# The first 35 microseconds of a two-block transformer kernel: a transpose cut in two, the first panel's matmul passes in another order, and row work moved between weight splits

## What was changed

- norm_g and c get a semaphore each. norm_g is transposed by itself as soon as it has landed; c (with norm_g a second time) is transposed behind the first group of x, into another bank, and copied by a second DVE instruction.
- ACT makes aT_hi of group 0 and splits w0 before it turns to c.
- The first six chunks run by operand (`chunk_by_parts`): all a_hi * w_hi passes of both tiles, then a_lo * w_hi, then a_hi * w_lo, each with its own wait. Before, all twelve waited for w_lo. Groups 1, 2 and 3 of x stand inside chunks 0 and 1, between the first and the second pass.
- ACT: the columns of groups 4 to 7 stand behind the splits of w3 to w6, each followed by one of the four squares of x; the last two squares stood behind the split of w8.
- DVE: the columns of groups 4 to 7 stand behind the splits of w3 to w6; `mean` stands behind the split of w7, and the second ada piece behind it (it stood behind the split of w6). Tile 0 is evicted ahead of the split of w9, tile 1 ahead of the split of w10; both stood ahead of the split of w10.

```diff
-        COLUMNS = ((0, 1), (2, 3), (4,), (5,), (6,), (7,), (), ())
+        BEHIND_SPLIT = (4, 5, 6, 7)
...
             act.wait_ge(par_ready, 1)
+            columns_hi(0, aT_hi, *norm)
+            split()
+            act.wait_ge(c_ready, 1)
             nc.scalar.activation(silu_c[:], col[:, C_C:C_C + KT], ACT.Exp, scale=-1.0).then_inc(silu_ready, 1)
...
             for slot in range(SLOTS):
-                if slot >= 2:
-                    for j in COLUMNS[slot]:
-                        columns_hi(j, aT_hi, *norm)
                 split()
-                if slot < 2:
-                    x_square(slot, 0)
+                if slot < 4:
+                    columns_hi(BEHIND_SPLIT[slot], aT_hi, *norm)
+                    x_square(slot % 2, slot // 2)
+                if slot == 3:
+                    act.nop().then_inc(var_ready, 1)
                 if slot == 5:
-                    for s in range(ST):
-                        x_square(s, 1)
-                    act.nop().then_inc(var_ready, 1)
                     root(0)
...
             for slot in range(SLOTS):
-                if slot >= 2:
-                    for j in COLUMNS[slot]:
-                        columns_lo(j, aT_lo, aT_hi, norm)
-                if slot == SLOTS - 1:
-                    scaled_out(lambda s: QKV_B[:, s, 0:PANEL])
+                if slot >= SLOTS - ST:
+                    scaled_out(lambda s: QKV_B[:, s, 0:PANEL], [slot - (SLOTS - ST)])
                 split()
-                if slot == 5:
+                if slot < 4:
+                    columns_lo(BEHIND_SPLIT[slot], aT_lo, aT_hi, norm)
+                if slot == 4:
                     mean(0, [D], 2)
-                if slot in (1, 3, 5, 7):
-                    ada(ADA_1, (1, 3, 5, 7).index(slot), 0)
                 if slot == 5:
                     inverse_rms(0)
+                if slot in (1, 4, 5, 7):
+                    ada(ADA_1, (1, 4, 5, 7).index(slot), 0)
...
+            def chunk_by_parts(slot, ahead):
...
+                pe.wait_ge(aT_hi_ready, slot + 1)
+                pe.wait_ge(hi_ready, ready)
+                for s in range(ST):
...
+                    for k in range(2):
+                        pe.matmul(PS[:, s, :], aT_hi[:, 2 * slot + k, s * P:(s + 1) * P], wh[:, k, :],
+                                  start=slot == 0 and k == 0, stop=False)
+                for j in ahead:
+                    x_group(j)
+                pe.wait_ge(aT_ready, base + slot + 1)
...
+                pe.wait_ge(lo_ready, ready)
...
+            for slot in range(SLOTS - 2):
+                if slot == 1:
+                    pe.wait_ge(c_ready, 1)
+                chunk_by_parts(slot, ((1,), (2, 3), (), (), (), ())[slot])
+                for j in ((), (4,), (5,), (6,), (7,), ())[slot]:
+                    x_group(j)
+            for slot in range(SLOTS - 2, SLOTS):
                 pe.wait_ge(aT_ready, base + slot + 1)
                 chunk(slot, KT)
-                for j in ((2, 3), (4,), (5,), (6,), (7,), (), (), ())[slot]:
-                    x_group(j)
```

More of the change, by code:

```diff
@@ L245, in block_kernel @@
         norm_landed, par_landed, misc_landed = sem("norm_landed"), sem("par_landed"), sem("misc_landed")
+        c_landed, c_T, c_ready = sem("c_landed"), sem("c_T"), sem("c_ready")
         norm_T = sem("norm_T")
@@ L730, in split @@
                 nc.scalar.activation(part_of(w_hi, m, width), part_of(raw, m, width), ACT.Copy).then_inc(hi_ready, 1)
-            for at, src in ((C_NORM, norm_g), (C_C, c_2)):
-                act.dma_start(PARAM[at:at + KT, 0, :], src.rearrange("a (r n) -> (a r) n", n=P)).then_inc(norm_landed, 16)
+            for at, src, done in ((C_NORM, norm_g, norm_landed), (C_C, c_2, c_landed)):
+                act.dma_start(PARAM[at:at + KT, 0, :], src.rearrange("a (r n) -> (a r) n", n=P)).then_inc(done, 16)
             give(act, "qkT_full", "pT_full", "sb_qkT", "sb_w_done")
@@ L909, in _ @@
             act.wait_ge(par_ready, 1)
-            nc.scalar.activation(silu_c[:], col[:, C_C:C_C + KT], ACT.Exp, scale=-1.0).then_inc(silu_ready, 1)
             columns_hi(0, aT_hi, *norm)
             split()
+            act.wait_ge(c_ready, 1)
+            nc.scalar.activation(silu_c[:], col[:, C_C:C_C + KT], ACT.Exp, scale=-1.0).then_inc(silu_ready, 1)
             columns_hi(1, aT_hi, *norm)
             split()
+            columns_hi(2, aT_hi, *norm)
             split()
-            columns_hi(2, aT_hi, *norm)
             columns_hi(3, aT_hi, *norm)
             for slot in range(SLOTS):
-                if slot >= 2:
-                    for j in COLUMNS[slot]:
-                        columns_hi(j, aT_hi, *norm)
                 split()
-                if slot < 2:
-                    x_square(slot, 0)
+                if slot < 4:
[3 more added lines that the diff above has]
+                    act.nop().then_inc(var_ready, 1)
                 if slot == 5:
-                    for s in range(ST):
-                        x_square(s, 1)
-                    act.nop().then_inc(var_ready, 1)
                     root(0)
@@ L1325, in copy_out, with scaled_out @@
                     nc.vector.tensor_copy(d, PS[:, s, 0:d.shape[-1]]).then_inc(acc_free[s], 1)
-            def scaled_out(dst):
-                for s in range(ST):
+            def scaled_out(dst, rows=range(ST)):
+                for s in rows:
                     products(s)
@@ L1561, in _ @@
             dve.wait_ge(norm_T, 1)
-            nc.vector.tensor_copy(col[:, 0:2 * KT], PS[:, 6, 0:2 * KT]).then_inc(par_ready, 1)
+            nc.vector.tensor_copy(col[:, 0:KT], PS[:, 6, 0:KT]).then_inc(par_ready, 1)
+            dve.wait_ge(c_T, 1)
+            nc.vector.tensor_copy(col[:, KT:2 * KT], PS[:, 5, KT:2 * KT]).then_inc(c_ready, 1)
             def g1(slot, kt):
@@ L1588, in _ @@
             split()
+            columns_lo(2, aT_lo, aT_hi, norm)
             split()
-            columns_lo(2, aT_lo, aT_hi, norm)
             columns_lo(3, aT_lo, aT_hi, norm)
@@ L2321, in _ @@
             keep_busy(6, B_O)
-            pe.wait_ge(norm_landed, 32)
-            pe.transpose(PS[:, 6, 0:2 * KT], PARAM[0:2 * KT, 0, :], ident[0:2 * KT, 0:2 * KT]).then_inc(norm_T, 1)
+            pe.wait_ge(norm_landed, 16)
+            pe.transpose(PS[:, 6, 0:KT], PARAM[0:KT, 0, :], ident[0:KT, 0:KT]).then_inc(norm_T, 1)
             base = T.ready(aT_ready, 8) - 8
             x_group(0)
[L2326 to L2329, removed]
+            pe.wait_ge(c_landed, 16)
@@ new lines, in _ @@
+            pe.transpose(PS[:, 5, 0:2 * KT], PARAM[0:2 * KT, 0, :], ident[0:2 * KT, 0:2 * KT]).then_inc(c_T, 1)
+            keep_busy(6, B_O)
+            def chunk_by_parts(slot, ahead):
+                m = n[0] % RING
+                n[0] += 1
+                ready = T.ready(lo_ready)
+                wh, wl = [t[:, m, :].rearrange("p (k n) -> p k n", k=2) for t in (w_hi, w_lo)]
+                pe.wait_ge(aT_hi_ready, slot + 1)
+                pe.wait_ge(hi_ready, ready)
+                for s in range(ST):
+                    if slot == 0:
+                        pe.wait_ge(acc_free[s], T.free(acc_free[s]))
+                    for k in range(2):
[4 more added lines that the diff above has]
+                pe.wait_ge(aT_ready, base + slot + 1)
+                for s in range(ST):
+                    for k in range(2):
+                        pe.matmul(PS[:, s, :], aT_lo[:, 2 * slot + k, s * P:(s + 1) * P], wh[:, k, :], start=False,
+                                  stop=False)
+                pe.wait_ge(lo_ready, ready)
+                for s in range(ST):
+                    for k in range(2):
+                        mm = pe.matmul(PS[:, s, :], aT_hi[:, 2 * slot + k, s * P:(s + 1) * P], wl[:, k, :], start=False,
+                                       stop=False)
+                mm.then_inc(chunk_used, 1)
```

## The computation

```python
def first_block(x, norm_g, w_in, ...):
    h = rms_norm(x, norm_g[0])                       # 256 x 2048
    proj = jnp.einsum('bsd,de->bse', h, w_in[0])     # 2048 x 8192
    qa, ka, va, ga, qb, kb, vb, gb = jnp.split(proj, splits, axis=-1)
    ...
def second_block(x, c, w_ada, b_ada, ...):
    c_act = jax.nn.silu(c)
    mod = (c_act @ w_ada[0] + b_ada[0])[:, None, :]  # 2048 x 12288, one row
    ...
```

## Where the time went without the edit

| | |
|---|---|
| median of three runs | 1899.86 us (1898.36 to 1901.44) |
| profiled execution | 1898.73 us, span of its trace 1897.0 us |
| PE busy | 1885.4 us |
| DVE busy | 1364.8 us |
| ACT busy | 1038.1 us |
| granted TensorE clock | 1.00 throughout |

### Its profile

One profiled execution on the slowest core, in us unless ns is written; L12 is line 12 of the kernel. 1 busy time (PEld: TensorE's weight loads), 2 busy tenths in 40 slices (PEclk: granted clock), 3 DMA queues, 4 the chain that ended last, 5 costly groups with the idle time before them and its releaser, 6 DMA issues.

```text
span 1897.0 us, 29931 instructions
## 1 busy us (share of the span) xinstructions
PE 1885.4 (99%) x9921; PEld 1601.8 (84%) x9921; DVE 1364.8 (72%) x1890; ACT 1038.1 (55%) x1689; POOL 101.7 (5%) x168
## 2 busy tenths in 40 slices
PE   9999999999999999999999999999999999999998
PEld 7888888888889988888888789888888888888886
DVE  7777777887867556678778877877777766655545
ACT  6545446564545544457654445666556666544444
POOL 3000001000000112212100000000000000000000
PEclk9999999999999999999999999999999999999999
DMA  8887777797776654476678885777777766565553
GB/s 298 287 311 262 252 265 268 262 358 270 276 266 228 235 166 132 135 225 201 215 253 289 296 305 167 250 238 232 232 238 237 232 199 188 161 207 190 194 195 137
DMA packets 233226, 443.53 MB, mean 234 GB/s; under 512 B 14363, under 2 KB 108197, under 8 KB 232000
## 3 DMA queue, kind: packets, MB, share of 16 engines
q1 hardware_dynamic: 229840, 428.27, 68.0%
q0 software_dynamic: 3248, 14.29, 2.4%
q10 hardware_dynamic: 64, 0.02, 0.0%
HBM read 438.28 MB, written 4.24 MB: 233 GB/s over the span
## 4 chain that ended last, share of the span: by engine, by line
PE 97%; DMA 1%; ACT 1%; DVE 0%; issue 0%; SPq 0%; ACTq 0%; DVEq 0%
PE PS L2094 56%; PE PS L2596 17%; PE PS L2600 8%; PE PS L2475 3%; PE PS L2485 2%; DMA raw<-in_w_in 1%; PE PS L2254 1%; PE PS L2263 1%; PE PS L2273 1%; PE PS L2274 1%; PE PS L2158 1%; PE PS L2271 1%; PE PS L2241 1%; PE PS L2243 1%; PE PS L2149 0%; PE PS L2230 0%
## 5 line engine op out<-in xcount | busy, mean ns | idle before, releaser
L2094 PE MATMUL PS<-w_hi,aT 128*128 128x512 f32 (+1 forms) x3232 | 1033.6, 394 | 1.6 <-issue 0.8
L1291 DVE TENSOR_TENSOR w_lo<-raw,w_hi 128x1024 fp32r<-128x1024 f32 (+2 forms) x624 | 754.4, 1214 | 384.9 <-ACT w_hi L730 377.8
L730 ACT ACTIVATE w_hi<-raw 128x1024 fp32r<-128x1024 f32 (+2 forms) x624 | 651.0, 1047 | 559.7 <-PE PS L2094 320.9
L2094 PEld LDWEIGHTS PS<-w_hi,aT 128*128 128x128 f32 x3232 | 605.7, 188 | 131.0 <-issue 5.4
L2094 PE MATMUL PS<-w_lo,aT 128*128 128x512 f32 (+1 forms) x1616 | 626.8, 388 | 0.0
L2596 PE MATMUL PS<-aT,w_hi 128*128 128x512 f32 x1376 | 432.8, 396 | 0.0
L2094 PEld LDWEIGHTS PS<-w_lo,aT 128*128 128x128 f32 x1616 | 304.0, 188 | 58.6 <-issue 0.2
L2600 PEld LDWEIGHTS PS<-aT,w_lo 128*128 128x128 f32 x1376 | 258.5, 188 | 61.1
L2600 PE MATMUL PS<-aT,w_lo 128*128 128x256 f32 x1376 | 270.3, 278 | 0.0
L1349 DVE SCALAR_TENSOR_TENSOR arena<-ada_raw,silu_c,arena 128x1024 f32<-128x1024 f32 x192 | 245.9, 1281 | 28.4 <-DMA ada_raw<-in_w_ada 28.0
L2596 PEld LDWEIGHTS PS<-aT,w_hi 128*128 128x128 f32 x1376 | 209.5, 189 | 0.5 <-issue 0.5
(11 more groups left out here) (283 smaller groups left out, 1439.3 us busy)
## 6 DMA issues: line engine op xcount, KB each, us to landing
raw<-in_w_in SPq DMA_DIRECT2D x248, 512.0 KB, 4.4
ada_raw<-in_w_ada SPq DMA_DIRECT2D x192, 512.0 KB, 4.8
raw<-in_w_up SPq DMA_DIRECT2D x176, 512.0 KB, 3.6
raw<-in_w_down SPq DMA_DIRECT2D x88, 512.0 KB, 4.1
raw<-in_w_out SPq DMA_DIRECT2D x32, 512.0 KB, 5.7
raw<-in_w_o SPq DMA_DIRECT2D x32, 512.0 KB, 6.0
raw<-in_w_uq SPq DMA_DIRECT2D x24, 384.0 KB, 3.4
raw<-in_w_ukv SPq DMA_DIRECT2D x16, 512.0 KB, 4.9
```

The costliest lines, as they stand in the source:

```text
L730: nc.scalar.activation(part_of(w_hi, m, width), part_of(raw, m, width), ACT.Copy).then_inc(hi_ready, 1)
L1291: nc.vector.tensor_tensor(part_of(w_lo, m, width), part_of(raw, m, width), part_of(w_hi, m, width).bitcast(F32), ALU.subtract).then_inc(lo ...
L2094: mm = pe.matmul(dst, l, r, start=first and j == 0, stop=last and j == 2)
```

## On the chip

Run time stayed within half a per cent, up by 0.28%.

The changed kernel takes **1903.79 us** (median of 20 runs, 1901.9 to 1906.36) against 1898.36 us before (20 runs on the same chips, 1897.79 to 1901.44): a ratio of **1.0028**, 95% interval 1.0022 to 1.0034, so 5.4 us slower. The time lies in the predicted range; it is above the likeliest case (1902.3), and in the place of the second rival (1903.7 to 1906.4). The profiled execution took 1903.51 us, with a span of 1901.6.

The account below looks back on a forecast made before the run. PE, busy 99%, was taken as the bound: its train restarts 2.4 us later behind late w9, with start and clock at zero. 1898.73 + 2.4 = 1901.1, for the median 1902.3; range 1899.2 to 1905.0.

Parts of the forecast that it names:

- the predicted range: Whole kernel: the measured time would lie between 1899.2 and 1905.0 us.
- the likeliest case: Whole kernel: 1902.3 us, by itself 1901.2 to 1903.6, with a chance of 62%.
- the second rival: The clock falls in PE's pause in chunk 8: 3.8 to 6.5 us slower in all, 1903.7 to 1906.4; chance 15%.
- The chain through ACT, DVE and SP: Head: late split of w7 delays the second ada piece, SP's fourth ada issue and w9; PE's train 2.4 us later.
- The squares: ACT: one square ahead of w6's split, one ahead of w7's, 1.16 us each; split of w7 at 28.52, before 26.94.
- The start worth nothing: Start of the head: chunk 0 begins some 3 us ahead of 10.05, but this adds zero to the time.
- Tile 0's eviction: Ahead of chunk 8: no longer waits for w9's split, so PE begins chunk 8 some 1.15 us ahead of before.
- "No new wait" behind the pause: Chunks 9 to 11 on PE: no further wait and no time regained; w11's w_lo near 46.9, wanted at 47.7.
- The clock: PE's gap in chunk 8: a gap of 3.5 us costs nothing more, the granted clock staying at 1.00.
- the sum: Whole kernel: profiled execution's 1898.73 + 2.4 = 1901.1, and for the median 1902.3.
- The sign named for it: Behind the gap in chunk 8: matmuls taking twice their time would show the prediction wrong.
- The base: Median of the kernel before that the forecast started from: 1899.86 us, with three runs shown.

Follow-up runs that it names:

- run 1: Changed kernel with the second ada piece put back behind the split of w6 on DVE: 1899.36 us, ratio 1.0005.
- run 5: Kernel before with only the second ada piece moved behind the split of w7 on DVE: 1901.09 us, ratio 1.0015.
- run 10: Changed kernel with only SP's order altered, w9 and w10 issued ahead of the fourth ada piece: 1899.34 us, ratio 1.0004.
- run 7: Changed kernel with the last two squares of x, and the mean after them, back behind the split of w8: 1900.67 us, ratio 1.0009.
- run 6: Kernel before with the change's start alone (norm_g by itself, w0 split ahead of c, six chunks by operand): 1898.60 us, ratio 1.0001.
- run 2: Changed kernel with both tiles evicted ahead of the split of w9: 1902.18 us, ratio 1.0021.
- run 3: Changed kernel with the second ada piece behind the split of w6 and both tiles evicted ahead of the split of w9: 1900.57 us, ratio 1.0009.
- run 8: Changed kernel with run 3's two corrections, and SP issuing w9 and w10 ahead of the fourth ada piece: 1897.93 us, ratio 0.9999.
- run 4: Changed kernel with 13 extra identity transposes on PE between the two halves of chunk 8: 1901.85 us, ratio 1.0020.

## Review

### Why the prediction was right, and where not

- **The chain through ACT, DVE and SP**: right step by step. Split of w7 at 28.89 (predicted 28.52), second ada piece used from 31.39 (31.06), ada issue 32.71 (32.36), w9 landed 37.95 (37.76), PE back at 41.01 (40.89). Runs 1, 5 and 10 show that it is the cause: undoing either end of it takes back some 4.4 us, and the ada line alone costs the kernel before 2.7.
- **The squares** (with the mean that follows them) are part of that chain: moving them back in run 7 brings the ada issue from 32.71 to 30.95 and the ratio from 1.0028 to 1.0009.
- **The start worth nothing**: right (run 6). Chunk 0 began at 7.22, 2.8 earlier; at the end of chunk 7 PE was 0.8 ahead (34.22 against 35.02), and nothing of it reached the end. Part of the 2.8 went to chunk 0's own first passes, which ran at half pace (last section).
- **Tile 0's eviction**: 0.84 gained (1.15 predicted) and lost again at once, as predicted.
- **"No new wait" behind the pause**: right for the head of the changed kernel. It was carried over to runs 2, 3 and 7, where it was wrong: with PE earlier or the transfers later, w11 and the ends of the next panels waited.
- **The clock: the step that failed**, a term of the sum that was put at 0 and measured about 1.5 to 1.9. That "by these rows a gap of 3.5 us costs nothing more" rested on a granted clock of 1.00 in two stretches of one execution in which PE did no work; the last section shows how little either tells. The sign named for it came, matmuls behind the gap at twice their time: 0.43 each from 42.02 to 42.88, where the earlier trace rows has 0.2275. The second rival, put at 15%, is what happened. The sum with it, 2.5 + 1.5 = 4.0, is nearer to the 5.4 of the medians. The sentence of the Trainium skill ("TensorE: Matmul & The Clock Gate", "HAM oscillation — how this bites in real kernels"), that matmuls held up by transfers resume on a lowered clock, was the better guide: the trace agrees, with 0.50 from 41 to 43.
- **That the time came so near is in part luck.** A loss of 2.4 us was forecast and 5.4 were measured. The sum stood on the median of three runs, 1899.86; that of twenty is 1898.36. On this base the likeliest would have been 1900.8 and the range would have ended at 1903.5, just below the measured 1903.79. The base, 1.5 too high, made up for half of the 3 us that the sum lacked.
- **What is left.** The two profiled spans differ by 4.6 us. Of this 3.9 is there at the fifteenth matmul behind the start of chunk 8. The executions differ by 3.8 us near 155 (first scores of a head at 158.62 against 154.86), by 3.45 near 1060 and by 4.6 near 1640. Between the last two the changed kernel waited twice for w_lo between 1100 and 1130, 0.6 us. Waits there show in the profiles of runs 5, 8 and 10 too (1.3, 0.7, 1.8) and in those of the others not. Whether they come more often in the changed kernel than before is open. Another part lies outside the span: the medians of the spans, 1901.65 and 1896.8 (85 runs of the kernel before), differ by 4.85 and not by 5.4. In eight of the changed kernel's twenty runs the time is 2.4 to 2.8 us longer than the span, in the 85 it is 1.7 to 1.9; no run shows why.

### What to carry to other kernels

When work that frees a load's buffer is moved later, look up what stands in the issuing queue behind that load: the delay hits every transfer there, whether or not its own buffer is free, and it arrives a whole flight later on another engine. Price a pause of PE by the slow matmuls behind it too. And follow a gain past the place where it is made, to the next point that waits for transfers: in run 3 the 2 us won at chunk 8 were lost at the end of that panel.

### What the hardware showed that I had not expected

**The clock fell after short pauses, and not always alike.** In the profiled executions it fell to half after PE had stood still for 3.03 us (changed kernel), 2.34 (run 3), 2.01 (run 5) and 1.84 (run 10); in runs 3, 5 and 10 it fell only when PE was already working again. It stayed at 1.00 after pauses of 1.71 (run 4), 1.68 (run 1) and 1.58 (run 7). Each of these is one execution, and they show no limit between the two groups. Behind the program's last matmul, which ends at nearly the same time in run 1 (1892.33) and in the kernel before (1892.29), the clock fell 2.1 us later in the first, and had not fallen at the end of the span, 4.7 us later, in the second. Run 1 and then the kernel before (columns as in the earlier trace rows):

```profile
1894.00:1895.00 1.00, 0.00 (x0) 0.00 (x0) 0.00 (x0) 0.00 (x0) 0.00 (x0) 0.71 1.04 381
```

```profile
1893.00:1897.00 4.00, 0.00 (x0) 0.00 (x0) 0.00 (x0) 0.00 (x0) 0.00 (x0) 1.00 0.74 269
```

The row at the end on which the prediction relied was one draw of this kind.

**The granted clock's column can miss the beginning.** It reads 1.00 for the first 10 us of both kernels. But in the kernel before four transposes of x begin at 5.57 and the next work 0.91 later, while eight from 12.90 take 0.79:

```profile
5.57 1.11 PE L2149 MATMUL PS<-ident,arena 128*128 128x128 f32 x4
6.48 1.06 PE L2140 MATMUL PS<-ident 128*128 128x128 f32 x4
...
12.90 1.03 PE L2149 MATMUL PS<-ident,arena 128*128 128x128 f32 x8
13.69 0.47 PE L2094 MATMUL PS<-w_hi,aT 128*128 128x512 f32 x1
```

In the changed kernel the first four matmuls of chunk 0 take from 7.22 to 9.06, 0.46 each, twice the time that one takes in the earlier trace rows:

```profile
7.22 2.04 PE L2342 MATMUL PS<-w_hi,aT 128*128 128x512 f32 x4
9.06 0.98 PE L2149 MATMUL PS<-ident,arena 128*128 128x128 f32 x4
9.77 1.20 PE L2349 MATMUL PS<-w_hi,aT 128*128 128x512 f32 x4
```

By its pace PE ran there at the lower level. So in these traces the 1.00 of the first 10 us says nothing of the clock, and the prediction's row of the first 2 us lies in them. The pace of the matmuls should be read beside that column.
